# Memory attention moved into the pipeline of fox and sliding attention

### What is the reference?

```python
def memory_attention(q, k, v):
    d = q.shape[-1]
    s = jnp.einsum('bshd,bmhd->bhsm', q, k) * d ** -0.5
    p = jax.nn.softmax(s, axis=-1)
    return jnp.einsum('bhsm,bmhd->bshd', p, v.astype(jnp.float32))

def second_block(x, mem, ...):
    ...
        o_fox = fox_attention(fq, fk, fv.reshape(B, S, FOX_HEADS, FOX_HD), log_f)      # 8 heads of 64, causal
        o_swa = swa_attention(sq, sk, sv.reshape(B, S, SWA_KV_HEADS, SWA_HD), swa_sinks[l], slopes)  # 8 heads of 64, window 128
        o_mem = memory_attention(mq, mk, mv.reshape(B, M, MEM_HEADS, MEM_HD))          # 4 heads of 128, 256 keys
        ...
        merged = (gates[:, :, 0] * (o_fox @ w_fox_o[l])
                  + gates[:, :, 1] * (o_swa @ w_swa_o[l])
                  + gates[:, :, 2] * (o_mem @ w_mem_o[l]))
        x = x + merged @ w_out[l]
        x = x + peer_ffn_2(rmsnorm(x, norm2_g[l]), ...)   # 128 experts a token, gathered
```

### What does the change do?

The memory items become the last 8 items of the first call, so there are 40 items in one pipeline, and the second call is gone. Its two beat shares are added (48 + 4 = 52). The keys and values land in the chunks of the projection that held fox keys and values, which are dead by then (`mkv = z[:, Y_FK:Y_SQ, :]`); their load is issued by SyncE after the other loads, and TensorE alone waits for it, ahead of the first memory item. The working tiles lie in other chunks than before, and the first weights of the gate projection are fetched at the start of the joint stage.

```diff
-def attention_stage(..., beats=None, spare=(), fetch=None):
-    per = P // vdim
+def attention_stage(..., beats=None, spare=(), fetch=None,
+                    sunk_to=None, whole_T=None, late_loads=()):
     N = len(items)
     sunk_from = N if sunk_from is None else sunk_from
+    sunk_to = N if sunk_to is None else sunk_to
+    sunken = lambda n: sunk_from <= n < sunk_to
     hosting = beats is not None
     SC, PO = (2, 1) if hosting else (3, 2)
-    apart = PO == 2 or all(items[n][4] % per != items[n + 1][4] % per for n in range(N - 1))
+    def lands(n):
+        if n >= sunk_to:
+            return 0, P, whole_T, items[n][4]
+        per = P // vdim
+        return items[n][4] % per * vdim, vdim, sunk_T if n >= sunk_from else oT, items[n][4] // per
+    apart = lambda n: PO == 2 or n < sunk_to and lands(n)[0] != lands(n - 1)[0]
     beats = (beats or Beats()).over(N + 4)
...
                 for dst, src in sunk_loads:
                     sp.dma_start(dst, src).then_inc(sinks_loaded, 16)
+                for dst, src in late_loads:
+                    sp.dma_start(dst, src).then_inc(late, 16)
...
+                    if n == sunk_to:
+                        pe.wait_ge(late, 16 * len(late_loads))
                     out = ps[n % SC][:, 0:width[n]]
...
-                    if n >= 2 or n and not apart:
-                        pe.wait_ge(taken, n - 1 if apart else n)
+                    if n >= 2 or n and not apart(n):
+                        pe.wait_ge(taken, n - 1 if apart(n) else n)
...
-            spare = [room[:, Y_GATE + 2 * u:Y_GATE + 2 * u + 2, :].rearrange("p a n -> p (a n)") for u in range(4)]
+            sunk_to = len(items)
+            mkv = z[:, Y_FK:Y_SQ, :]
+            items += [(z[:, Y_MQ + head, here(t)], mkv[:, head, :], None, [mkv[:, 4 + head, j * P:(j + 1) * P] for j in range(2)], head, t - first, None)
+                      for head in range(GH) for t in tiles]
+            spare = [room[:, c:c + 2, :].rearrange("p a n -> p (a n)") for c in (Y_SKV, Y_FF, 3 * DC + 4, 3 * DC + 6)]
             attention_stage(nc, own("foxa"), k, items, FH, FD, foxT, sunk_from=sunk_from, sinks=sinks, sunk_T=swaT, beats=beats["attention"], spare=spare,
+                            sunk_to=sunk_to, whole_T=memT, late_loads=[(mkv, memory)],
+                            fetch=lambda sp: first_tile.fetch(sp, ins["w_in_2"][Y_GATE:Y_N]),
                             sunk_loads=[(alibi[:], ins["alibi"]), (sinks[:], ins["swa_sinks"].to_broadcast([P, SH]))],
                             loads=kept if half else [], saves=[] if half else [(there, here_) for here_, there in kept])
-        with ExitStack() as mem:
-            mkv = Room(nc, mem, own("mem")).sb("mkv", [P, 8, NMEM])
-            items = [(z[:, Y_MQ + head, here(t)], mkv[:, head, :], None, [mkv[:, 4 + head, j * P:(j + 1) * P] for j in range(2)], head, t - first, None)
-                     for head in range(GH) for t in tiles]
-            attention_stage(nc, own("mema"), k, items, GH, GD, memT, loads=[(mkv[:], memory)], beats=beats["mema"],
-                            spare=[room[:, c, :] for c in [Y_GATE] + list(range(3 * DC + 4, 4 * DC))],
-                            fetch=lambda sp: first_tile.fetch(sp, ins["w_in_2"][Y_GATE:Y_N]))
...
-MIXER_LENGTHS = {"n3": 2, "p2": 40, "hn": 15, "vt": 0, "attention": 48, "mema": 4, "pg": 42, "mg": 21, "po": 12, "n4": 2,
+MIXER_LENGTHS = {"n3": 2, "p2": 40, "hn": 15, "vt": 0, "attention": 52, "pg": 42, "mg": 21, "po": 12, "n4": 2,
                  "choose": 67}
```

More of the change, by code:

```diff
@@ L812, in _, with attention_stage @@
                 dve.tensor_copy(kk[:, :, :, NOPE:QH], bcast(kr[:], MH, 2)).then_inc(heads, 1)
-def attention_stage(nc, name, k, items, heads, vdim, oT, sunk_from=None, sinks=None, sunk_T=None, sunk_loads=(), loads=(), saves=(), beats=None, spare=(), fetch=None):
-    per = P // vdim
+def attention_stage(nc, name, k, items, heads, vdim, oT, sunk_from=None, sinks=None, sunk_T=None, sunk_loads=(), loads=(), saves=(), beats=None, spare=(), fetch=None,
+                    sunk_to=None, whole_T=None, late_loads=()):
     N = len(items)
     sunk_from = N if sunk_from is None else sunk_from
+    sunk_to = N if sunk_to is None else sunk_to
+    sunken = lambda n: sunk_from <= n < sunk_to
     hosting = beats is not None
     SC, PO = (2, 1) if hosting else (3, 2)
-    apart = PO == 2 or all(items[n][4] % per != items[n + 1][4] % per for n in range(N - 1))
+    def lands(n):
[4 more added lines that the diff above has]
+    apart = lambda n: PO == 2 or n < sunk_to and lands(n)[0] != lands(n - 1)[0]
     beats = (beats or Beats()).over(N + 4)
@@ L835, in attention_stage @@
         po = [r.ps(f"po{u}") for u in range(PO)]
-        loaded, saved, sinks_loaded = r.sem("loaded", "saved", "sinks_loaded")
+        loaded, saved, sinks_loaded, late = r.sem("loaded", "saved", "sinks_loaded", "late")
         scored, biased, maxed, exped, sunk, weighed, turned, copied, summed, taken, chain = r.sem(
@@ L881, in weigh_values @@
                 def weigh_values(n):
-                    vs, at = items[n][3], (items[n][4] % per) * vdim
+                    vs, (at, size, _, _) = items[n][3], lands(n)
                     pe.wait_ge(copied, n + 1)
-                    if n >= 2 or n and not apart:
-                        pe.wait_ge(taken, n - 1 if apart else n)
+                    if n >= 2 or n and not apart(n):
+                        pe.wait_ge(taken, n - 1 if apart(n) else n)
                     for j, v in enumerate(vs):
-                        last = pe.matmul(po[n % PO][at:at + vdim, 0:P], v, pT[n % 2][:, j * P:(j + 1) * P],
+                        last = pe.matmul(po[n % PO][at:at + size, 0:P], v, pT[n % 2][:, j * P:(j + 1) * P],
                                          start=j == 0, stop=j == len(vs) - 1)
@@ L911, in _ @@
                                        accum_out=total[:, n:n + 1]).then_inc(exped, 1)
-                        if n >= sunk_from:
+                        if sunken(n):
                             h = items[n][4]
@@ L956, in take @@
                 def take(n):
-                    h, t = items[n][4], items[n][5]
-                    at = (h % per) * vdim
+                    t, (at, size, dst, h) = items[n][5], lands(n)
                     dve.wait_ge(summed, n + 1)
-                    dve.tensor_copy((sunk_T if n >= sunk_from else oT)[at:at + vdim, h // per, t * P:(t + 1) * P], po[n % PO][at:at + vdim, 0:P]).then_inc(taken, 1)
+                    dve.tensor_copy(dst[at:at + size, h, t * P:(t + 1) * P], po[n % PO][at:at + size, 0:P]).then_inc(taken, 1)
                 for step in range(N + 4):
```

### What does the profiler show before the change?

The page is one execution under the profiler, slowest core; times in us unless marked ns, Lnnn a source line. Parts: engine busy times, 40 slices in busy tenths (PEclk is TensorE's granted clock), DMA queues, the critical chain, the costliest instruction groups (busy, mean ns, idle before and its releaser), DMA issues. The chain is left out here.

```text
span 4270.0 us, 46461 instructions
## 1 busy us (share of the span) xinstructions
PE 3190.7 (75%) x16422; PEld 1593.8 (37%) x16422; DVE 2527.2 (59%) x6260; ACT 864.6 (20%) x2369; POOL 1164.1 (27%) x1028
## 2 busy tenths in 40 slices
PE   4976388779367566598879996698879886666666
PEld 3853288444123111163345551353345551111111
DVE  5557766432874677745744558645744458855554
ACT  1113200110121111213622111123622111111111
POOL 0000000000344344432323334232323334444443
PEclk9997698889678777796789997796989997766666
DMA  4520000111799999998889999696889999999998
GB/s 177 180 82 1 6 1 1 47 61 67 304 402 414 371 412 419 402 394 316 307 323 385 373 367 383 260 392 238 298 329 389 355 367 416 409 420 417 418 420 359
DMA packets 201655, 1246.97 MB, mean 292 GB/s; under 512 B 24461, under 2 KB 28813, under 8 KB 66965
## 3 DMA queue, kind: packets, MB, share of 16 engines
q0 software_dynamic: 147456, 1073.81, 62.7%
q1 hardware_dynamic: 53976, 170.32, 10.8%
HBM read 1239.54 MB, written 4.46 MB: 291 GB/s over the span
## 5 line engine op out<-in xcount | busy, mean ns | idle before, releaser
L232 POOL DMA_INDIRECT held_pair<-in_experts,held_expert x1024 | 1163.9, 1137 | 3078.4 <-PE held_acc L252 1867.9
L252 PE MATMUL held_acc<-held_pair,held_diag 64*64 64x512 f32 x8192 | 1411.7, 786 | 602.0 <-ACT held_diag L278 563.4
L298 DVE CUSTOM_DVE_ANT_0 held_pair<-held_pair,held_hrow 128x1024 f32<-128x1024 f32 x1024 | 1248.6, 1223 | 779.4 <-DMA held_pair<-in_experts,held_expert 771.0
L252 PEld LDWEIGHTS held_acc<-held_pair,held_diag 64*64 64x64 f32 x8192 | 270.6, 158 | 1470.3 <-ACT held_diag L278 1254.9
L278 ACT ACTIVATE held_diag<-held_bands,held_weight 128x64 f32<-128x64 f32 x1024 | 347.8, 340 | 1424.0 <-DVE held_weight L293 1389.2
L271 ACT ACTIVATE held_bent<-held_dot 128x2 f32<-128x2 f32 x512 | 104.0, 203 | 747.9 <-DVE held_dot L298 719.7
L1605 PE MATMUL c_ps<-held_hT,c_w 128*128 128x256 f32 (+1 forms) x480 | 148.9, 465 | 0.0
L617 PE MATMUL pgh_ps<-held_hT,pgh_w 128*128 128x256 f32 x608 | 141.2, 385 | 0.0
L617 PE MATMUL p2h_ps<-held_hT,p2h_w 128*128 128x256 f32 x576 | 133.9, 386 | 0.0
L1649 DVE COPY held_room<-c_ps 128x256 f32<-128x256 f32 (+1 forms) x48 | 24.6, 513 | 178.7 <-PE c_ps L1605 178.7
L617 PEld LDWEIGHTS pgh_ps<-held_hT,pgh_w 128*128 128x128 f32 x608 | 112.4, 190 | 43.0 <-issue 28.4
(11 more groups left out here) (465 smaller groups left out, 3844.8 us busy)
## 6 DMA issues: line engine op xcount, KB each, us to landing
pgh_w<-in_w_in SPq DMA_DIRECT2D x38, 512.0 KB
p2h_w<-in_w_in SPq DMA_DIRECT2D x36, 512.0 KB
p_raw<-in_w_in SPq DMA_DIRECT2D x34, 512.0 KB
p_w_ada<-in_w_ada SPq DMA_DIRECT2D x16, 1024.0 KB, 6.5
held_pair<-in_experts,held_expert POOLq DMA_INDIRECT x1024
held_first_tile<-in_w_in SPq DMA_DIRECT2D x20, 512.0 KB, 9.9
c_w<-in_w_peer_q SPq DMA_DIRECT2D x20, 512.0 KB
ada_w<-in_w_ada SPq DMA_DIRECT2D x4, 2048.0 KB, 8.5
```

What stands on the lines that cost most here:

```text
L232: pool.indirect_dma_start(self.pair[m % BUFS][:], None, self.layers[t // TT][0], bass.IndirectOffsetOnAxis(ap=self.expert[:, t % TT, s:s + ...
L252: last = pe.matmul(self.sum_of(i)[to * BAND:(to + 1) * BAND], diag[band, :], up[band, turn * WIDE:(turn + 1) * WIDE], start=s == 0, stop=s ...
L298: ins = dve.tensor_tensor_reduce(down, down, self.hrow[:, t % TT, :], 1.0, 0.0, ALU.mult, ALU.add, self.dot[:, t % 2, s:s + 1])
```

### How fast was the old version?

| what | value |
|---|---|
| time, median of three runs | 4273.46 us |
| the profiled execution: its own time | 4271.92 us |
| the profiled execution: span of the trace | 4270.0 us |
| TensorE busy | 3190.7 us (75%) |
| VectorE busy | 2527.2 us (59%) |
| ScalarE busy | 864.6 us (20%) |
| GpSimd busy | 1164.1 us (27%) |
| DMA, mean over the span | 292 GB/s, 1246.97 MB |
| gathers of experts (software queue) | 1073.81 MB, 62.7% of 16 engines' span |

### What did the forecast say?

The prediction took DMA, with its stream of expert gathers, to bound the kernel from the first expert layer on. 38 us of recovered idle time plus 5 us from lighter steps made 43 us, so 4230 us, 4212 to 4252 in 8 of 10 cases.

### What happened to the run time?

New time over old: 0.989, so faster.

The changed kernel took 4224.18 us (median of 4 runs, 4218.72 to 4227.89) beside 4273.23 us for the kernel before in the same runs: a ratio of 0.989, 95% interval 0.9869 to 0.9911, so 49 us less. The profiled execution took 4225.38 us with a span of 4223.6 us. So stretches of a trace are compared here by their own lengths, not by where they stand.

A forecast was written before the change was run, and what follows sets the result against it.

The forecast's parts named there:

- DMA stands idle at the joint: Where memory attention begins in each half of the second mixer, DMA runs empty; recovering that time gives 43 us, 4230 us.
- 38 us at the joint: DMA idle where memory attention begins, 18 us in the first half and 20 in the second, all counted as recovered.
- 5 us more from lighter fox and sliding steps: Fox and sliding steps, not held by DMA alone, carry 1.13 instead of 1.28 gathers each: an estimated 5 us saved.
- The wait for the keys and values: At memory attention's start no engine takes gathered rows: VectorE stands still 11.27 us, TensorE about 15.5 us a half.
- The way to the other side: Eight lockstep memory items at over 5 us a point eat the gain in both halves: near 4280 us; slower given 0.04.

### Why was the prediction right, and which of its terms were off?

The main cause of the measured gain is that the points of memory attention now carry their even share of the gathers of experts, so that DMA no longer idles there. With only the shares of gathers changed from 48 and 4 to 39 and 13 in the kernel before, two stages and the wait for the load left as they were, it took 4236.7 us (ratio 0.9925, 0.9895 to 0.9955), and 38.3 of the 44.7 us that the change saves in the trace came. With the change in place but the gathers dealt as thinly to the memory items as before, it took 4247.1 us, about half of the gain. The points of memory attention kept DMA 32 and 34% busy in the two halves before, and 81 and 83% with the shares alone changed.

- **That DMA stands idle at the joint, and that this time can be had back: right.** The forecast was 43 us less and 4230; measured were 49 us and 4224.18. From the first attention score to the end of the gate projection, in both halves, the kernel before took 675.2 us and the changed one 630.5. The idle part of DMA in the attention stretches, one minus the busy share times the length, was 191.3 x 0.22 + 211.2 x 0.31 = 107.6 us before and 166.3 x 0.12 + 187.2 x 0.23 = 63.0 us after: 44.6 us less, beside the 44.7. This agreement is bookkeeping and no proof that DMA sets the time: the same bytes pass at nearly the same rate, so whatever shortens the stretch shows as less idle DMA. What shows the cause is the kernel with the shares alone changed. And DMA doesn't bound the whole stretch: ahead of the memory items TensorE was busy for 118.8 of 134.7 us and 137.1 of 152.7 before, with DMA 84 and 72% busy.
- **38 us at the joint: too much.** The 38 us idle there became 3.4 + 1.4 + 3.4 + 1.3 = 9.5 us (87 and 91% busy over 26.0 and 15.6 us, 87 and 92% over 26.1 and 16.2), so some 29 us came back.
- **5 us more from lighter fox and sliding steps: the term that was mis-sized.** Of the 44.6 us of idle DMA the other 16 lie ahead of the memory items. I had priced a gather taken out of these steps at about a microsecond. The first 31 fox and sliding steps became 12.3 and 10.0 us shorter with three gathers fewer by VectorE's dot products (35 instead of 38) and four by TensorE's matmuls. With the even shares alone they carried eight fewer and were 29.1 and 28.1 us shorter, with even shares and the load hidden 26.7 and 17.5: 2.2 to 3.6 us a gather. The points behind them became 7.6 and 6.0 us longer with eight gathers more and the wait left in place, about 1 us each. The gain is this difference in price. That one term was 9 us too large and the other 11 too small is luck in the total.
- **What the price is made of: in part the clock.** With the even shares alone TensorE was busy 25.8 and 21.3 us less in these steps. The matmuls of the attention, the same in both kernels, took 6.8 and 7.0 us less, and those of the gathers 19.0 and 14.3 us less. Before, the matmuls of one gather took 1.51 and 1.30 us in the mean, so eight gathers fewer make 12.1 and 10.4 us by an estimate. The rest, some 14 and 11 us, is the same work done faster, while the granted clock rose from 0.74 to 0.85 and from 0.84 to 0.93. Why it rose isn't shown, and no run holds it fixed.
- **The wait for the keys and values, which I put first: real, but not all of it was the load's, and it isn't the main cause.** VectorE stood still for 11.27 us and TensorE for some 15.5 us a half. With the load hidden and nothing else changed, the time from the last sliding value product to the first memory score fell from 18.5 and 18.0 us to 7.7 and 8.4; what stays is the drained gathers and the change of stage. The 20.4 us came back in the trace (20.6), although DMA had been 99 to 100% busy filling the ring all through the wait; the kernel took 4257.8 us (ratio 0.9964, 0.9936 to 0.9992). With the shares already even, hiding the load took 20.9 us out of the same time and brought 7.5 us by the trace and 15 by the medians (4236.7 to 4221.6 us). With the load issued late in the joint pipeline TensorE stood still for 7.2 us and the kernel took 4222.6 us, no loss that can be measured. So what such a wait costs while DMA is full isn't settled by these runs.
- **The longer pipeline itself: not needed.** Two stages with the load hidden and even shares took 4221.6 us. They kept the working tiles and the fetch of the gate weights where they were, so these parts of the change aren't needed either. The order in which the three parts are added changes what each brings: shares first bring 38 us and the load then 7.5; the load first brings 20.6 us, joining then 5.8 and the shares last 18.3, by single traces. So no split of the 44.7 us into three fixed parts is shown.
- **The way to the other side, memory items in lockstep at over 5 us: the lockstep came, at a lower price.** From the fifth memory item on TensorE waits 1.24 us a step for VectorE's copy; a step takes 3.8 us, and only one that carries two gathers 5.05.

Left open is what else a gather costs in a fox or sliding step. One candidate stands in the trace of the changed kernel: in the first 124.7 us of the first half ScalarE loads its function tables 19 and 18 times, at 1283 ns each, going to and fro between the exponential of the attention and the activation of the experts. ScalarE's table loads there:

```profile
L924 ACT ACT_TABLE_LOAD x19 | 24.4, 1283 | 4.9 <-PEq L1798 4.6
L271 ACT ACT_TABLE_LOAD x18 | 23.1, 1283 | 0.3
```

The Trainium skill (ScalarE: Activation LUTs, "What ACT_TABLE_LOAD costs") states 1283 ns for the load and a drain on top of it; the trace agrees on the load, and shows no drain of its own: the next activation starts some 0.02 us after the load ends. No run here took the table loads away by themselves. Dealing the same gathers to every second point left 16 and 15 loads in the first half's 31 steps, where the changed kernel has 18 and 18, and the steps took 121.5 us beside 122.4; a point with two gathers has a price of its own, so this decides nothing.

### What carries over to other kernels?

When a background stream is dealt out over the stages of a kernel by a fixed table, look for stages whose share is far below what their time could carry: here a stage that waits on its own chain of short steps took gathers at about 1 us each where a busy one paid 2.2 to 3.6 us. Before hiding a load, measure how much of the gap is the load's: here 16 of the 36.5 us between the sliding and the memory items stayed when it was hidden. And try the table first: two numbers gave most of what a rebuilt pipeline gave.

### What did the runs show of the hardware?

- A load of 1 MB took 9.5 us in a stretch where DMA was 100% busy with gathers, and 5.2 us in one where it was 78% busy. The Trainium skill (DMA: Bandwidth & Descriptors, "Issuing engines are not separate DMA queues") says that transfers issued by different engines run on the same 16 DMA engines and interleave; these two durations are in line with that. They are not enough to show it: issued behind other loads at the start of the stage, the same load took 11.2 us with DMA 86 and 83% busy.
- The granted clock moves such comparisons by 10 us. The first stage of the second half took 133.9 us at a granted clock of 0.93 with the shares alone even, and 144.5 us at 0.86 with the load hidden too, for the same steps. The 10.6 us lie in TensorE's busy time, 123.0 and 133.6 us. Three windows near the start of this stage, of the kernel with the load hidden and then of the one without:

```profile
2906.00:2922.00 16.00, 16.00 (x40) 3.96 (x38) 7.47 (x19) 7.32 (x14) 2.32 (x2) 0.50 0.57 203
2922.00:2946.00 24.00, 24.00 (x68) 9.86 (x69) 9.08 (x27) 9.68 (x19) 2.81 (x3) 0.50 0.39 132
2946.00:2960.00 14.00, 14.00 (x69) 5.88 (x69) 9.17 (x25) 7.93 (x15) 4.50 (x4) 1.00 0.61 204
```

```profile
2913.00:2929.00 16.00, 16.00 (x39) 3.89 (x37) 7.03 (x19) 6.90 (x13) 2.32 (x2) 0.50 0.41 137
2929.00:2936.00 7.00, 7.00 (x30) 2.62 (x27) 3.52 (x10) 4.54 (x9) 2.20 (x2) 0.91 0.46 152
2936.00:2960.00 24.00, 24.00 (x132) 10.80 (x132) 17.51 (x50) 16.60 (x33) 6.28 (x5) 1.00 0.73 244
```

  A granted clock of 0.50 is the lower of the two levels, 1.2 GHz. In the first kernel the lower level lasted through the 40 us of the first two windows, in which TensorE was busy without a break, and the clock came back only at about 2946, 41 us after the stage began; in the second it came back 18 us after the start. Both were mostly at the lower level already ahead of the stage, when TensorE waited some 8 us for the reloaded values. Why one got its clock back earlier isn't shown.
